# Hybrid transformer layer on eight cores: GELU and SiLU by tanh, compressed values five tiles further on, first local row ahead

### Which function is being tuned?

```python
proj = rms_norm(x, mix_pre_g) @ w_in
u_pool, u_conv, q, kv, gate_logits = split(proj)
y_pool = pool_mixer(u_pool, pool_w, pool_scale)
# conv_mixer: gated input, causal depthwise conv, then
h = silu(layer_norm(h, ln_g, ln_b)); y_conv = h @ pw
# compress, for keys and for values: 63 blocks of 32 positions, stride 16
k_c, v_c = gelu(flat @ w1) @ w2
# attention, for each of 2 key groups: over all keys (top 16 blocks of 64
# are all of them here), over a window of 512, over the compressed keys
out = g0 * (pc @ v_c) + g1 * (p_sel @ v_s) + g2 * (p_win @ v_w)
mix = concatenate([y_pool, y_conv, out]) @ w_out
x = x + rms_norm(mix, mix_post_g)
# then the cross attention (wq, wk, wv, wo) and the MLP (w1, w2)
```

### What was edited?

- GELU and SiLU are no longer one function of ScalarE each. `gelu_input`, `gelu_cube` and `gelu_output` on VectorE and a square and a tanh on ScalarE compute twice the GELU; SiLU becomes an affine step, a tanh of half its input and a product on VectorE. The factor 0.5 is applied where the products that follow are evicted.
- The low parts of the output weight pieces 0 and 1 go to GpSimd. The high part of piece 1 moves into ScalarE's loop over the value tiles, after tile 4.
- The first row of sub-stage 1 is put ahead of tile 0 (AFTER). The product that makes the compressed values moves from tile 0 to tile 4, into PSUM bank 0.

The core of the diff (semaphore names, constants and the two small tiles' declarations left out; `hid_t` is the first part of the tile `pu`):

```diff
...
@@ -96,7 +97,7 @@
 UNSPLIT = ("memT", "wk", "a", "g", "p", "q", "ck", "cv")
 STORED = ("memT", "x", "memT2")
-POOLED = (("wout", 5),)
+POOLED = (("wout", 0), ("wout", 1), ("wout", 5))
 SPLIT_NO, USE_NO, SQ_NO = {}, {}, {}
 LOW_NO = {}
@@ -157,7 +158,7 @@
 TILES = [NT if kind == 0 else WIN_SLOTS + 1 for _, kind in SUB]
 TILE0 = [sum(TILES[:s]) for s in range(len(SUB) + 1)]
-AFTER = ((0, 1, 2, 3), (-1, 0, 1, 2), (-1, 0, 1, 3), ())
+AFTER = ((-1, 0, 1, 2), (-1, 0, 1, 2), (-1, 0, 1, 3), ())
 def attention_order():
...
@@ -522,6 +524,14 @@
                 pool.dma_start(dst, src).then_inc(const_in, 16)
+            def low_part(piece):
+                high, low = split_of(piece)
+                pool.wait_ge(hi_done, SPLIT_NO[piece])
+                pool.tensor_tensor(low, raw_of(piece)[:, :], high.bitcast(F32), ALU.subtract).then_inc(lo_pool, 1)
+
+            low_part(("wout", 0))
+            low_part(("wout", 1))
+
             for what, s, r in ORDER:
                 if what == "row":
                     g, kind = SUB[s]
@@ -544,11 +554,7 @@
                         pool.tensor_scalar(cc, cc, c[:, 0:1], gates[:, 3 * h:3 * h + 1], ALU.mult, ALU.mult)\
                             .then_inc(at_["pn"], 1)
-            for piece in POOLED:
-                high, low = split_of(piece)
-                pool.wait_ge(hi_done, SPLIT_NO[piece])
-                pool.tensor_tensor(low, raw_of(piece)[:, :], high.bitcast(F32), ALU.subtract).then_inc(lo_pool, 1)
-
+            low_part(("wout", 5))
             for s in range(3):
                 if s == 0:
@@ -768,21 +774,21 @@
             compress_hidden(1, 0)
             pe.wait_ge(v_lo, NT)
             score_row(0, 1)
-            pe.wait_ge(cp["gelu"], 2)
+            compress_hidden(1, 1)
+            score_row(0, 2)
+            pe.wait_ge(cp["gelu"], 1)
             for ht in range(2):
                 last = nc.tensor.matmul(ps[:, 4, 256:382], cw2k[:, ht, :, :], hid_c[0][:, ht, :], start=ht == 0, stop=ht == 1)
             last.then_inc(cp["kc"], 1)
-            score_row(0, 2)
-            compress_hidden(1, 1)
             pe.wait_ge(pool_done, 2)
             pe.wait_ge(gate_ev, 1)
             for c in range(2):
                 last = nc.tensor.matmul(ps[:, 6, (2 + c) * P:(3 + c) * P], pw[:, c, :], pm[:, c, :], start=True, stop=True)
             last.then_inc(cv["pool"], 1)
+            compress_hidden(1, 2)
             score_row(0, 3)
-            compress_hidden(1, 2)
-            pe.wait_ge(cv["silu"], 2)
+            pe.wait_ge(cv["silu"], 1)
             for m in range(2):
                 for c in range(2):
                     last = nc.tensor.matmul(ps[:, 7, (2 + m) * P:(3 + m) * P], cpw[:, c, m * P:(m + 1) * P], ca[:, c, :],
@@ -791,11 +797,10 @@
             compress_hidden(1, 3)
             def compressed_values():
-                pe.wait_ge(cp["gelu"], 4)
-                pe.wait_ge(cv["pw_l"], 2)
+                pe.wait_ge(cp["gelu"], 2)
                 for g in range(NKV):
                     for ht in range(2):
-                        last = nc.tensor.matmul(ps[0:NCMP, 7, HD * g:HD * g + HD],
+                        last = nc.tensor.matmul(ps[0:NCMP, 0, HD * g:HD * g + HD],
                                                 hid_c[1][:, ht, g * NCMP:(g + 1) * NCMP], cw2v[:, ht, :], start=ht == 0, stop=ht == 1)
                 last.then_inc(cp["vc"], 1)
@@ -842,18 +847,23 @@
             pe.wait_ge(k_hi, 6)
             pe.wait_ge(k_lod, 4)
             pe.wait_ge(k_zero, 1)
-            pe.wait_ge(cv["pool_l"], 2)
             tiles = [(s, t) for what, s, t in ORDER if what == "tile"]
             done = 0
             for what, s, k in ORDER[QPK:]:
                 if what == "row":
+                    if (s, k) == (2, 0):
+                        pe.wait_ge(cp["vc_l"], 1)
                     score_row(s, k)
                 else:
+                    if done == 1:
+                        pe.wait_ge(cp["in"], 2)
+                    if done == 2:
+                        pe.wait_ge(cv["pool_l"], 2)
                     key_tile_transposed(s, k)
-                    if done == 0:
+                    if done == LAG:
+                        pe.wait_ge(at_["exp"], QPK + 3)
                         compressed_values()
-                    if done == LAG:
-                        pe.wait_ge(cp["vc_l"], 1)
+                        pe.wait_ge(cv["pw_l"], 2)
                     behind = done - LAG - tiles.index((2, 0))
                     for n in () if behind == 0 else (behind - 1, behind) if behind == 1 else (behind,):
@@ -1097,13 +1107,13 @@
             def by_group(x):
                 return x.rearrange("p (g c) -> p g c", g=NKV)
-            def gelu(kv):
-                act.wait_ge(used, USE_NO[("ck", "cv")[kv], 3])
-                halves = ps[:, 4 + kv, 0:2 * CMC].rearrange("p (t c) -> p t c", t=2)
-                A(pos_hid[:, kv, :], halves[:, :, CMC - 1], ACT.Copy).then_inc(cp["pos"], 1)
-                act.wait_ge(cp["pos"], kv + 1)
-                for t in range(2):
-                    A(hid_c[kv][:, t, :], halves[:, t, 0:CMC - 1], ACT.Gelu_apprx_tanh, bias=pos_hid[:, kv, t:t + 1]).then_inc(cp["gelu"], 1)
+            def gelu_square(kv):
+                act.wait_ge(cp["in"], kv + 1)
+                A(hid_t, hid_c[kv][:, :, :], ACT.Square).then_inc(cp["sq"], 1)
+
+            def gelu_tanh(kv):
+                act.wait_ge(cp["cube"], kv + 1)
+                A(hid_t, hid_t, ACT.Tanh, scale=GELU_CUBE * GELU_IN).then_inc(cp["th"], 1)
             for t in range(NT):
                 if t < NT - 1:
@@ -1114,6 +1124,8 @@
                 if t >= NT - WIN_SLOTS:
                     last = A(v_st[:, t + WIN_SLOTS, :, 0:HD], by_group(ps[:, t % 4, P:2 * P]), ACT.Copy, scale=rs_x[:, t:t + 1])
                 last.then_inc(v_hi, 1)
+                if t == 4:
+                    hi(("wout", 1))
                 if t == 3:
                     for c in range(2):
                         act.wait_ge(cv["dev"], c + 1)
@@ -1124,8 +1136,9 @@
                 if t == 6:
                     for c in range(2):
                         act.wait_ge(cv["z"], c + 1)
-                        A(ca[:, c, :], ca[:, c, :], ACT.Silu, bias=smc("ln_b", c), scale=smc("ln_g", c)).then_inc(cv["silu"], 1)
-                    gelu(0)
+                        A(ca[:, c, :], ca[:, c, :], ACT.Identity, bias=smc("ln_b", c), scale=smc("ln_g", c)).then_inc(cv["y"], 1)
+                    act.wait_ge(cv["y"], 2)
+                    A(ch[:, :, 0:P], ca[:, :, :], ACT.Tanh, scale=0.5).then_inc(cv["th"], 1)
             def exp_row(s, r):
                 kind = SUB[s][1]
@@ -1141,25 +1154,27 @@
                     A(p_win[:, r, WIN:WKEYS], sc[:, WROW + WIN:WROW + WKEYS], ACT.Exp, bias=nb[:, 1:2], scale=-1.0,
                       accum_out=sums[:, kind, r, 0:1]).then_inc(at_["exp"], 1)
-            hi(("wout", 1))
+            gelu_square(0)
+            hi(("wout", 2))
             exp_row(0, 0)
-            hi(("wout", 2))
+            gelu_tanh(0)
+            hi(("wout", 3))
             exp_row(0, 1)
-            hi(("wout", 3))
+            hi(("wout", 4))
+            exp_row(0, 2)
             act.wait_ge(cp["kc"], 1)
             for g in range(NKV):
                 rows = slice(HD * g, HD * g + HD)
-                A(kw[rows, g, WIN:WIN + NCMP], ps[rows, 4, 256 + g * NCMP:256 + (g + 1) * NCMP], ACT.Copy).then_inc(k_hi, 1)
-            exp_row(0, 2)
-            hi(("wout", 4))
+                A(kw[rows, g, WIN:WIN + NCMP], ps[rows, 4, 256 + g * NCMP:256 + (g + 1) * NCMP], ACT.Copy,
+                  scale=0.5).then_inc(k_hi, 1)
             exp_row(0, 3)
             act.wait_ge(cv["pool"], 1)
             for c in range(2):
                 A(mix_h[:, c, :], ps[:, 6, (2 + c) * P:(3 + c) * P], ACT.Copy, scale=smc("pool_scale", c)).then_inc(cv["pool_h"], 1)
             act.wait_ge(cv["pw"], 1)
             for m in range(2):
-                A(mix_h[:, 2 + m, :], ps[:, 7, (2 + m) * P:(3 + m) * P], ACT.Copy).then_inc(cv["pw_h"], 1)
-            gelu(1)
+                A(mix_h[:, 2 + m, :], ps[:, 7, (2 + m) * P:(3 + m) * P], ACT.Copy, scale=0.5).then_inc(cv["pw_h"], 1)
+            gelu_square(1)
             def copy_tile(s, t):
@@ -1185,9 +1200,11 @@
                     exp_row(s, k)
                 else:
                     copy_tile(s, k)
-                if (what, s, k) == ("tile", 0, 0):
+                if (what, s, k) == ("row", 1, 0):
+                    gelu_tanh(1)
+                if (what, s, k) == ("tile", 0, LAG + 1):
                     act.wait_ge(cp["vc"], 1)
-                    A(vc[0:NCMP, :, 0:HD], by_group(ps[0:NCMP, 7, 0:P]), ACT.Copy).then_inc(cp["vc_h"], 1)
+                    A(vc[0:NCMP, :, 0:HD], by_group(ps[0:NCMP, 0, 0:P]), ACT.Copy, scale=0.5).then_inc(cp["vc_h"], 1)
                 if (what, s, k) == TAKE:
                     take_output(0)
                 if (what, s, k) == FINISH:
@@ -1517,7 +1534,6 @@
```

(77 more changed lines are left out.)

### What does the profiler show before the change?

The page is one execution under the profiler, slowest core; times in us unless marked ns, Lnnn a source line. Parts: engine busy times, 40 slices in busy tenths (PEclk is TensorE's granted clock), DMA queues, the critical chain, the costliest instruction groups (busy, mean ns, idle before and its releaser), DMA issues.

```text
span 374.6 us, 4919 instructions; the slowest of 8 cores (368.6 to 374.6 us)
## 1 busy us (share of the span) xinstructions
PE 344.6 (92%) x1801; PEld 290.2 (77%) x1801; DVE 261.3 (70%) x455; ACT 238.3 (64%) x332; POOL 49.9 (13%) x73
## 2 busy tenths in 40 slices
PE   0999899999999999779879998999889999998994
PEld 0888787688899999767758786888668888887773
DVE  1786726967737226878867587566798989778793
ACT  2366204419853259886768548548878998877971
POOL 2020060000000002556662101000030000000000
PEclk9999979999999999989999999999989999999999
DMA  7999995196406036700332399998899999999951
GB/s 178 310 335 301 342 295 200 42 123 153 143 28 203 12 111 204 242 3 1 115 119 105 105 321 338 297 306 294 216 301 287 293 326 317 291 317 336 336 203 56
DMA packets 24552, 79.67 MB, mean 213 GB/s; under 512 B 4007, under 2 KB 5431, under 8 KB 24528
## 3 DMA queue, kind: packets, MB, share of 16 engines
q1 hardware_dynamic: 23488, 76.21, 65.9%
q0 software_dynamic: 1040, 3.15, 3.6%
HBM read 78.88 MB, written 0.76 MB: 213 GB/s over the span
## 4 chain that ended last, share of the span: by engine, by line
PE 55%; issue 27%; DVE 7%; ACT 5%; DMA 2%; POOL 2%; SPq 0%; DVEq 0%; POOLq 0%; ACTq 0%
PE ps L376 10%; PE ps L378 10%; PE ps L377 10%; PE ps L592 5%; PE ps L610 4%; PE ps L746 2%; DMA raw<-in_wk 2%; PE ps L652 2%; PE ps L758 1%; PE ps L681 1%; DVE ps L1562 1%; PE ps L759 1%; PE ps L729 1%; DVE sq_sum L1330 1%; DVE w_l L1338 1%
## 5 line engine op out<-in xcount | busy, mean ns | idle before, releaser
L1338 DVE TENSOR_TENSOR w_l<-raw,w_h 128x1024 fp32r<-128x1024 f32 x60 | 72.2, 1242 | 18.1 <-ACT w_h L1026 17.5
L1026 ACT ACTIVATE w_h<-raw 128x1024 fp32r<-128x1024 f32 x62 | 63.5, 1053 | 5.5 <-DMA raw<-in_w 2.9
L1336 DVE SCALAR_TENSOR_TENSOR w_l<-raw,sm,w_h 128x1024 fp32r<-128x1024 f32 x40 | 49.4, 1281 | 6.3 <-ACT w_h L1024 6.0
L1024 ACT ACTIVATE w_h<-raw,sm 128x1024 fp32r<-128x1024 f32 x40 | 44.9, 1148 | 9.0 <-DMA raw<-in_w 3.7
L592 PE MATMUL ps<-mT,raw 128*128 128x256 f32 x128 | 30.7, 403 | 9.4 <-DMA raw<-in_wk 9.4
L592 PEld LDWEIGHTS ps<-mT,raw 128*128 128x128 f32 x128 | 25.9, 204 | 13.3 <-DMA raw<-in_wk 9.4
L376 PE MATMUL ps<-w_h,aT_h 128*128 128x512 f32 x76 | 30.2, 398 | 0.8 <-DVE w_l L1336 0.8
L377 PE MATMUL ps<-w_l,aT_h 128*128 128x512 f32 x76 | 29.7, 390 | 0.0
L378 PE MATMUL ps<-w_h,aT_l 128*128 128x512 f32 x76 | 29.6, 390 | 0.0
L376 PE MATMUL ps<-w_h,hidT_h 128*128 128x512 f32 x64 | 25.2, 393 | 1.3 <-DVE hidT_l L1680 1.3
L1593 DVE TENSOR_TENSOR pt_l<-ps,pt_h 128x512 fp32r<-128x512 f32 (+1 forms) x28 | 18.9, 688 | 10.0 <-ACT pt_h L1171 9.6
(11 more groups left out here) (281 smaller groups left out, 807.8 us busy)
## 6 DMA issues: line engine op xcount, KB each, us to landing
raw<-in_w SPq DMA_DIRECT2D x64, 512.0 KB, 19.8
raw<-in_in_t SPq DMA_DIRECT2D x10, 512.0 KB, 10.7
raw<-in_wk SPq DMA_DIRECT2D x8, 512.0 KB, 11.6
raw<-in_xT SPq DMA_DIRECT2D x8, 512.0 KB, 12.7
raw<-in_wout SPq DMA_DIRECT2D x8, 512.0 KB, 5.6
raw<-in_wv SPq DMA_DIRECT2D x8, 512.0 KB, 10.2
raw<-in_wq SPq DMA_DIRECT2D x8, 512.0 KB, 9.3
raw<-in_wo SPq DMA_DIRECT2D x8, 512.0 KB, 14.3
```

Source lines behind the costliest of these rows:

```text
L1024: A(w_h[s][:, :], src, ACT.Copy, scale=smc(gain, k)).then_inc(hi_done, 1)
L1026: A(w_h[s][:, :], src, ACT.Copy).then_inc(hi_done, 1)
L1336: V.scalar_tensor_tensor(low, src, smc(gain, k), high.bitcast(F32), ALU.mult, ALU.subtract).then_inc(lo_done, 1)
L1338: V.tensor_tensor(low, src, high.bitcast(F32), ALU.subtract).then_inc(lo_done, 1)
```

### What were the times without the change?

| | |
|---|---|
| median of 3 runs | 378.7 us (377.56 to 389.79) |
| the profiled execution's own time | 376.4 us |
| its span, slowest of 8 cores | 374.6 us (others from 368.6) |
| TensorE busy | 344.6 us, 92% |
| VectorE busy | 261.3 us, 70% |
| ScalarE busy | 238.3 us, 64% |
| GpSimd busy | 49.9 us, 13% |
| chain that ended last | PE 55%, issue 27%, DVE 7%, ACT 5% |
| TensorE idle, 157 to 168 us | 2.8 of 11.0 us, granted clock 0.84 |
| DMA share, 225 to 300 us | 0.97 |

### What was predicted before the run?

TensorE was taken to be fed by a chain of short ScalarE and VectorE work; 7.6 + 0.7 - 3.3 = 5 us on 378.7 us, with lower runs near 378, gave 383.5 us, range 379 to 388.

### What happened to the run time?

The kernel now needs 1.3% more time.

The changed kernel took 382.38 us (median of 4 runs, 381.21 to 384.13), the kernel before 377.61 us on the same chip. The ratio is 1.0127, 95% interval 1.0097 to 1.0157: the change made the kernel slower by about 4.8 us. Some executions of every kernel are some per cent slower, at a lower granted clock on one half of the cores, and are left out of all medians and ratios here, as the run of 389.79 us of the kernel before is (with it, its median is 378.15 us). Run again beside the experiments, the kernel before took 375.93 us; each experiment's ratio, which is the safer number, differs from the quotient of the medians by up to 0.15%. The profiled execution took 382.52 us, its span is 380.7 us on core 1 (before: 374.6 us on core 3).

The account below looks back on a forecast made before the run.

Parts of the forecast that it names:

- new wait of ScalarE: ScalarE, at the high part of the second output weight piece after value tile 4: stands still from about 129 to 142.4 us.
- The deferred work: ScalarE and VectorE work in a row after the wait: 9.1 us, first row maximum about 151.5 us, 7.6 us later.
- Table loads and placement: GELU, SiLU and exp switches removed, first local row ahead of tile 0, compressed values later: together about 3.3 us gained.
- the added steps in VectorE's chain: Two short GELU steps in VectorE's chain of row maxima: about 0.7 us added.
- the sum: Whole kernel: 7.6 us late start plus 0.7 us added steps minus 3.3 us gain, 5 us slower.
- The two table loads: On the chain that ended last, two loads of 1.28 us, at 156.41 and 160.99 us, disappear.
- The placement of the local row: First local row ahead of tile 0 and compressed values away from the start of the tiles: another 0.7 us gained.
- The strongest way to the other side: Wait hidden by row maxima and splits closer together; 3.3 us and a steadier TensorE clock on top: about 375 us.

### Why was the prediction right, and where it was not?

The kernel was said to go from 378.7 to 383.5 us, within 379 to 388, by a new wait of ScalarE. It measured 382.38 us, 1.27% above before.

1. **The main cause holds.** The high part of the second output weight piece was moved into the loop over the value tiles, and its buffer is free only when TensorE has read the value weights for the last tile. ScalarE stood still 13.84 us for that, until 142.66 us on the profiled core, and TensorE's value product is what ended the wait. With that move alone in the kernel before, the time was 384.64 us beside 375.93 us, ratio 1.0218: over 8 us more. With the move alone undone in the changed kernel the ratio to the kernel before fell from 1.0127 to 0.9986, about 5.3 us less. This wait is why the change made the kernel slower.

2. **Its size was right, to a few tenths.** The deferred work was summed to 9.1 us (its terms add up to 9.0) and the first row maximum put at about 151.5 us, 7.6 us late. It started at 151.28 us on the profiled core; over all cores it moved from 1.28 to 8.72 us behind the last value tile, 7.44 us. TensorE did run on to the last tile in four banks meanwhile: its granted clock was 1.00 from 128.8 to 142.6 us and it was busy 13.77 of 13.80 us there.

3. **Less of the gain came through than was summed.** Table loads and placement were to bring 3.3 us against 0.7 us for the added steps in VectorE's chain, 2.6 us net. By the next selection row, the first row maximum of the next group over all keys, 1.84 us had come back (34.82 against 29.22 us, with 7.44 us lost at the start); it was 2.4 us on four cores and 1.2 us on the other four, for the reason of step 4. With the wait undone the kernel was only 1.33 us ahead of the one before at that point, as one of the added GELU steps met a subtraction of GpSimd and took 1.96 instead of 0.42 us on every core, which the sum had not in it. The two table loads were put at 2.56 us: set back in their place, they delayed that point by 2.49 us, of which about 1.8 us remain on cores where the clock did not fall longer with them. The Trainium skill, "ScalarE: Activation LUTs", section "What ACT_TABLE_LOAD costs", gives about 1283 ns for the load and about 1380 ns of drain on top, 2.66 us for every switch. The load is 1.28 us in every row here, but two switches delayed the stage by 2.49 us together and not 5.3, and the activation starts within 0.02 us of the load's end (load at 144.25, activation at 145.55 us), so no such drain shows in this schedule.

4. **What was left out of the sum.** The wait also lowered TensorE's clock. On core 1 it was granted 0.80 from 142.6 to 151.3 us, where TensorE was busy for 4.29 of 8.70 us; with the wait undone it stayed at 1.00 on every core for 18 us behind the last value tile. On core 5 a stretch of 16 compression products at the lower clock took 3.62 us instead of 1.95, and two row maxima then waited 0.46 and 0.92 us for their scores:

```profile
150.20 3.62 PE L687 MATMUL ps<-cm_v,raw 128*128 128x127 f32 x16
```

So it was on four cores, where the clock stayed at 0.50 for 6.8 us at this place, and there the next selection row comes about 35.4 us behind the last value tile; on the other four its fall there lasted 3.4 us or had come earlier, and the row comes at 34.2 us. This step was missed, and it ate part of the gain.

5. **The placement of the local row was mis-sized.** It was estimated, together with the later compressed values, at 0.7 us. In the changed kernel with the wait undone, putting that row back behind the first tile cost 5.3 us (380.92 against 375.62 us), 2 to 3 us of it by a fall of TensorE's clock while tiles were multiplied with the values. The row is not a gain by itself of that size, as the kernel before had it behind the tile and, with 375.93 us, was level with the version that has it ahead and no wait. My reading, not tested apart: the row ahead of the tile uses a stretch in which VectorE has nothing to do (2.58 us idle without it), and VectorE needs that time because the change puts more steps between its maxima.

6. **The strongest way to the other side did not happen.** It had the wait hidden by closer row maxima, for a time of about 375 us. After the wait, the four maxima took 9.2 us from the first start to the last, against 8.7 us before (151.28 to 160.50, 143.91 to 152.65 us).

The total fell close to the forecast because the late start was right and the later stages passed it on: 5.60 us late at the next selection row, 5.59 us at the split of piece 5, 5.2 us at the end. In part it was luck too: neither the fall of the clock nor the GELU step beside GpSimd was in the sum; the wait itself kept the second away, and the first cost about 1.2 us, on four cores only.

### What carries over to other kernels?

Before a step is moved ahead in an engine's program, look at what its destination buffer is waiting for, and not only at whether its source has landed: a wait inside an in-order program holds back everything behind it, here 13.84 us of idle time, after which the attention started 7.4 us later. Work that is moved to another engine or earlier also changes what it meets there. Try each part of a bundle alone: one line of this change cost over 8 us by itself, while another, which looked like a detail, kept 5.3 us away.

### What was not expected of the hardware?

- A GELU product of VectorE on 128x252 elements took 0.42 us alone and 1.96 us while GpSimd subtracted one 128x1024 tile from another (2.38 us), on all eight cores of the run with the wait undone. The Trainium skill, "GPSIMD Engine Reference", section "Key points", says that GpSimd shares its SBUF interfaces with VectorE and that they contend when VectorE has two SBUF inputs. The trace agrees: this product reads two SBUF tiles. A row maximum on 128x256, which reads one tile of SBUF and one of PSUM, ran inside the same low part at 143.19 us and took its usual 0.49 us.
- What a fall of TensorE's clock costs depended on where it came. With the local row back behind the tile (and the wait undone), the granted clock was about 0.50 from 168 to 172 us on five cores, and a product of a tile with the values took 0.80 instead of 0.48 us; on the three cores whose clock had fallen and risen again before that stretch, the stage ended about 2 to 3 us sooner.
